# First input projection with high and low activations as one 512-column moving operand

### What does this kernel compute?

```
h = rmsnorm(x, norm_mix_g[l])
proj = h @ w_in[l]                       # 2048 -> 4096
u = proj[..., :POOL_WIDTH]               # 1024 columns, pooling branch
qkv = proj[..., POOL_WIDTH:].reshape(B, S, 3, N_HEADS, HEAD_DIM)
y_pool = rmsnorm(pool_mixer(u, pool_w[l], pool_scale[l]), pool_out_norm_g[l])
y_attn = rmsnorm(dilated_attention(qkv[:, :, 0], qkv[:, :, 1], qkv[:, :, 2], slopes), attn_out_norm_g[l])
x = x + jnp.concatenate([y_pool, y_attn], axis=-1) @ w_out[l]
```

### Which lines change?

Chunks 4, 3, 5, 1 and 0 (the positions 2 to 6 in the order) are computed in halves of 256 output columns. For each weight tile one matmul has the high and the low activations, 2 x 256 columns, as its moving operand, so that high x high collects in columns 0 to 255 of a bank and high x low in columns 256 to 511; a second matmul with the low weights and the 256 high columns is added to the first half. The host lays the weights of these chunks out so that a unit has 512 input features and 256 output columns. Each half has a set of banks of its own for four units. When it is done, ScalarE copies the second halves of the banks to SBUF, and VectorE adds the first halves to them and scales the sum. Chunk 6 changes places with chunk 4, the numbers of the bank uses (slots) grow from 8 to 13, and all later ones shift by them.

```diff
-H_IN, H_OUT, H_MLP, H_IN2, H_GATE, H_OUT2, H_FFN = 0, 4, 8, 48, 58, 74, 76
+H_IN, H_OUT, H_MLP, H_IN2, H_GATE, H_OUT2, H_FFN = 0, 7, 11, 51, 61, 77, 79
...
-IN_ORDER = (2, 4, 6, 3, 5, 1, 0, 7)
+IN_ORDER = (2, 6, 4, 3, 5, 1, 0, 7)
 POOL_ORDER = (2, 3, 0, 1)
+IN_WIDE = (2, 3, 4, 5, 6)
+IN_SLOT = {}
+_slot = 0
+for _p in range(8):
+    IN_SLOT[_p] = _slot
+    _slot += 2 if _p in IN_WIDE else 1
+IN_END = [IN_SLOT[_p] + (1 if _p in IN_WIDE else 0) for _p in range(8)]
...
+def in_drained(slot):
+
+    return H_IN + slot // 2 + 2
...
+        def wide_first(p, between):
+
+
+            for q in range(UA):
+                i, k0 = IN_SLOT[p] + q // (UA // 2), WIDE_K * q % KT
+                if q % (UA // 2) == 0:
+                    pe.wait_ge(drained[i % 2], in_drained(i) - 1)
+                pe.wait_ge(sem["lo_ready"], R_IN * 8 + UA * p + q + 1)
+                wh, wl = (flat(w[:, q % LEAD]).rearrange("p (k n) -> p k n", k=WIDE_K) for w in (w_hi, w_lo))
+                for f in range(2):
+                    o, cols = SETS[i % 2][f], slice(f * P, (f + 1) * P)
+                    for k in range(WIDE_K):
+                        mm(o[:], wh[:, k, cols], flat(hop[:, k0 + k]), start=k0 + k == 0, stop=False)
+                        m = mm(o[:, 0:S], wl[:, k, cols], hop_hi[:, k0 + k], start=False, stop=k0 + k == KT - 1)
+                m.then_inc(sem["unit_done"], 1)
+                between(UA * p + q)
...
         for p in range(1, 8):
-            (token_chunk if IN_ORDER[p] >= 6 else chunk)(R_IN, UA * p, H_IN + p // 2, p % 2, between=first_mixer)
+            if p in IN_WIDE:
+                wide_first(p, first_mixer)
+            else:
+                token_chunk(R_IN, UA * p, H_IN + IN_SLOT[p] // 2, IN_SLOT[p] % 2, between=first_mixer)
...
+        def first_lo(j):
+
+            p, q = j // UA, j % UA
+            if p not in IN_WIDE or q % (UA // 2) != UA // 2 - 1:
+                return
+            half_chunk = q // (UA // 2)
+            act.wait_ge(sem["unit_done"], R_IN * 8 + j + 1)
+            for f in range(2):
+                m = copy(T(4 * IN_ORDER[p] + 2 * half_chunk + f), SETS[(IN_SLOT[p] + half_chunk) % 2][f][:, S:2 * S])
+            m.then_inc(sem["in_lo"], 1)
...
+        def scaled_half(p, half_chunk):
+
+            s = (IN_SLOT[p] + half_chunk) % 2
+            o = T(4 * IN_ORDER[p] + 2 * half_chunk, 2)
+            dve.wait_ge(sem["in_lo"], 2 * IN_WIDE.index(p) + half_chunk + 1)
+            for f in range(2):
+                m = V.tensor_tensor(o[:, f], SETS[s][f][:, 0:S], o[:, f], ALU.add)
+            then(m)
+            V.tensor_tensor(o, o, by_token(inv0, 2), ALU.mult).then_inc(drained[s], 1)
...
             if j == 63:
                 scaled_chunk(7)
+                dve.sem_inc(drained[1], 1)
             if j >= LEAD:
                 split(R_IN, j + LEAD)
-            if j % UA == UA - 1 and 0 < j // UA < 7:
-                scaled_chunk(j // UA)
+            if j // UA in IN_WIDE and j % (UA // 2) == UA // 2 - 1:
+                scaled_half(j // UA, j % UA // (UA // 2))
+            if j == 2 * UA - 1:
+                scaled_chunk(1)
...
-            p = IN_ORDER.index(g // 2)
-            pool.wait_ge(drained[p % 2], H_IN + p // 2 + 2)
+            slot = IN_SLOT[IN_ORDER.index(g // 2)] + g % 2
+            pool.wait_ge(drained[slot % 2], in_drained(slot))
```

More of the change, by code:

```diff
@@ L237, in wide_columns, with wide_first_columns @@
     return np.stack(cols).reshape(len(WIDE), UA, P, UK, COLS)
+def wide_first_columns(inputs):
+    w = np.reshape(inputs["w_in"], (D, -1))
+    cols = [w[:, IN_ORDER[p] * COLS:(IN_ORDER[p] + 1) * COLS].reshape(UA // 2, WIDE_K, P, 2, WIDE_COLS).transpose(3, 0, 2, 1, 4)
+            for p in IN_WIDE]
+    return np.stack(cols).reshape(len(IN_WIDE), UA, P, UK, COLS)
 def shape_constants():
@@ L285, with two_blocks @@
 s_y_psum s_y s_z s_glu_psum s_glu glu_in x_normed x_parked x_back op_hi sig_free merged_hi merged_ready res_ready stored
-wide_lo gate_rows_in gate_bias merged_turned merged_kept half_added half_gained act_chain dve_chain pool_chain scratch_out rows_ready inverse_ready cleared""".split()
-def two_blocks(nc, a, consts, columns, x_by_dim, s5_in, s5_blocks, small_in, wide_in2, out):
+wide_lo gate_rows_in gate_bias in_lo merged_turned merged_kept half_added half_gained act_chain dve_chain pool_chain scratch_out rows_ready inverse_ready cleared""".split()
+def two_blocks(nc, a, consts, columns, x_by_dim, s5_in, s5_blocks, small_in, wide_in1, wide_in2, out):
     ctx = ExitStack()
@@ L528, in _ @@
                 c = IN_ORDER[4 * g + j // UA]
-                load(R_IN + 4 * g, j, w_in[j % UA, :, :, c * COLS:(c + 1) * COLS])
+                p = 4 * g + j // UA
+                load(R_IN + 4 * g, j, wide_in1[IN_WIDE.index(p), j % UA] if p in IN_WIDE else w_in[j % UA, :, :, c * COLS:(c + 1) * COLS])
                 if g == 0 and 5 <= j < 9:
@@ L789, in stored @@
         def stored(p):
-            pe.wait_ge(drained[p % 2], H_IN + p // 2 + 2)
+            pe.wait_ge(drained[IN_END[p] % 2], in_drained(IN_END[p]))
         def pool_product(groups, banks):
@@ L1430, in _ @@
                 split(R_IN, j + LEAD)
+            first_lo(j)
             first_mixer(j)
@@ L2172, in scaled_chunk @@
         def scaled_chunk(p):
+            s = IN_SLOT[p] % 2
             dve.wait_ge(sem["unit_done"], R_IN * 8 + UA * (p + 1))
@@ L2177, in scaled_chunk @@
                     m = V.tensor_scalar(T(4 * IN_ORDER[p], 4)[:, :, t * P:(t + 1) * P],
-                                        SETS[p % 2][t][:].rearrange("p (h d) -> p h d", h=4), inverse(SUM_X, t), None, ALU.mult)
-                m.then_inc(drained[p % 2], 1)
+                                        SETS[s][t][:].rearrange("p (h d) -> p h d", h=4), inverse(SUM_X, t), None, ALU.mult)
+                m.then_inc(drained[s], 1)
                 return
             for b in range(2):
-                m = V.tensor_tensor(T(4 * IN_ORDER[p] + 2 * b, 2), halves(SETS[p % 2][b][:]), by_token(inv0, 2), ALU.mult)
-            m.then_inc(drained[p % 2], 1)
+                m = V.tensor_tensor(T(4 * IN_ORDER[p] + 2 * b, 2), halves(SETS[s][b][:]), by_token(inv0, 2), ALU.mult)
+            m.then_inc(drained[s], 1)
+        def scaled_half(p, half_chunk):
[6 more added lines that the diff above has]
+            V.tensor_tensor(o, o, by_token(inv0, 2), ALU.mult).then_inc(drained[s], 1)
         DT, MAG, THR, SIN, HALF, COS, RE, IM, DEN, FRE, FIM, T0, T1, K = range(14)
@@ L3259 @@
                     ("in_s5_blocks", s5_in_blocks(inputs)), ("in_small_columns", small_columns(inputs)),
-                    ("in_wide_columns", wide_columns(inputs))):
+                    ("in_wide_first", wide_first_columns(inputs)), ("in_wide_columns", wide_columns(inputs))):
         arrays[name] = np.ascontiguousarray(v)
@@ L3264 @@
     two_blocks(nc, aps, consts, laid_out["in_columns"], laid_out["in_x_by_dim"], laid_out["in_s5"],
-               laid_out["in_s5_blocks"], laid_out["in_small_columns"], laid_out["in_wide_columns"], out)
+               laid_out["in_s5_blocks"], laid_out["in_small_columns"], laid_out["in_wide_first"], laid_out["in_wide_columns"], out)
     r = run_bass_kernel_spmd(nc, [arrays], core_ids=[0])
```

### Where does the old version spend its time?

One profiled execution on the slowest core, in us unless ns is written; L12 is line 12 of the kernel. 1 busy time (PEld: TensorE's weight loads), 2 busy tenths in 40 slices (PEclk: granted clock), 3 DMA queues, 4 the chain that ended last, 5 costly groups with the idle time before them and its releaser, 6 DMA issues.

```text
span 2601.1 us, 35126 instructions
## 1 busy us (share of the span) xinstructions
PE 2566.4 (99%) x12360; PEld 2143.4 (82%) x12360; DVE 2024.1 (78%) x2572; ACT 1361.2 (52%) x1774; POOL 284.1 (11%) x312
## 2 busy tenths in 40 slices
PE   9999999999999999999999999999999999999998
PEld 8998888888888887888888777888788888888887
DVE  5888788888888889776686888787866666666798
ACT  6445565656565656555556444444544444444444
POOL 0021051424232000071000000000000000000000
PEclk9999999999999999999999999999999999999999
DMA  9667788888788886756555766789566666666785
GB/s 316 227 212 243 236 272 270 267 272 293 263 268 280 288 268 214 268 172 220 175 165 176 251 227 210 243 302 322 182 202 193 193 193 192 193 193 193 258 298 188
DMA packets 283628, 611.09 MB, mean 235 GB/s; under 512 B 19932, under 2 KB 21152, under 8 KB 281600
## 3 DMA queue, kind: packets, MB, share of 16 engines
q1 hardware_dynamic: 279104, 583.54, 68.5%
q0 software_dynamic: 4416, 26.13, 2.8%
HBM read 599.08 MB, written 11.29 MB: 235 GB/s over the span
## 4 chain that ended last, share of the span: by engine, by line
PE 90%; DVE 5%; ACT 2%; issue 2%; DMA 1%; DVEq 0%; SPq 0%; ACTq 0%
PE ps L636 89%; DVE w_lo L1989 1%; DVE arena L1984 1%; ACT w_hi L1273 1%; DMA w_raw<-in_w_gate 1%; DVE hid_lo_part L2345 0%; DMA w_raw<-in_w_in 0%; PE ps L756 0%; PE ps L777 0%; DVE arena L2742 0%; DVE x L2004 0%; ACT arena L1273 0%; DVE arena L3005 0%; DVE w_lo L2491 0%; PE ps L1197 0%
## 5 line engine op out<-in xcount | busy, mean ns | idle before, releaser
L1273 ACT ACTIVATE w_hi<-w_raw 128x1024 fp32r<-128x1024 f32 (+1 forms) x898 | 948.3, 1057 | 1152.7 <-PE ps L636 1041.3
L1989 DVE TENSOR_TENSOR w_lo<-w_raw,w_hi 128x1024 fp32r<-128x1024 f32 x809 | 1008.8, 1249 | 467.0 <-ACT w_hi L1273 463.2
L636 PE MATMUL ps<-w_hi,hop_part 128*128 128x512 f32 x4264 | 1333.9, 391 | 2.5 <-DVE hop_part L2391 1.2
L636 PEld LDWEIGHTS ps<-w_hi,hop_part 128*128 128x128 f32 x4264 | 800.5, 188 | 176.2 <-issue 6.7
L636 PE MATMUL ps<-w_lo,hop_part 128*128 128x512 f32 x2132 | 829.7, 389 | 0.0
L636 PEld LDWEIGHTS ps<-w_lo,hop_part 128*128 128x128 f32 x2132 | 400.4, 188 | 81.5
L636 PE MATMUL ps<-w_hi,hid_hi_part 128*128 128x512 f32 x992 | 387.6, 391 | 5.8 <-DVE hid_lo_part L2345 5.8
L636 PE MATMUL ps<-w_hi,hid_lo_part 128*128 128x512 f32 x992 | 386.0, 389 | 0.0
L636 PE MATMUL ps<-w_lo,hid_hi_part 128*128 128x512 f32 x992 | 386.0, 389 | 0.0
L636 PE MATMUL ps<-hop_part,w_hi 128*128 128x256 f32 (+1 forms) x1312 | 273.7, 331 | 5.9 <-DVE hop_part L1984 5.9
L1984 DVE SCALAR_TENSOR_TENSOR arena<-arena,cs 128x768 f32<-128x768 f32 x240 | 259.6, 1082 | 0.3
(11 more groups left out here) (320 smaller groups left out, 1430.9 us busy)
## 6 DMA issues: line engine op xcount, KB each, us to landing
arena<-in_ada_w SPq DMA_DIRECT2D x256, 384.0 KB, 5.2
w_raw<-in_ffn_w_in SPq DMA_DIRECT2D x176, 512.0 KB, 4.5
w_raw<-in_w_up SPq DMA_DIRECT2D x128, 512.0 KB, 4.4
w_raw<-in_w_down SPq DMA_DIRECT2D x128, 512.0 KB, 5.0
w_raw<-in_w_gate SPq DMA_DIRECT2D x128, 512.0 KB, 4.2
w_raw<-in_ffn_w_out SPq DMA_DIRECT2D x88, 512.0 KB, 4.6
w_raw<-in_w_in SPq DMA_DIRECT2D x87, 512.0 KB, 4.2
w_raw<-in_w_out SPq DMA_DIRECT2D x64, 512.0 KB, 5.3
```

Source lines behind the costliest of these rows:

```text
L636: return nc.tensor.matmul(o, w, r, start=start, stop=stop, skip_group_check=True)
L1273: return nc.scalar.activation(o, i, ACT.Copy, scale=scale)
L1989: V.tensor_tensor(w_lo[:, j % LEAD, :, 0:cols], w_raw[:, j % RAW, :, 0:cols], w_hi[:, j % LEAD, :, 0:cols].bitcast(F32), ALU.subtract).the ...
```

### What were the times without the change?

| | before |
|---|---|
| time, median of 3 (lowest to highest) | 2603.35 us (2602.87 to 2606.58) |
| span of the profiled execution | 2601.1 us |
| TensorE busy over the span | 2566.4 us, 99% |
| VectorE busy over the span | 2024.1 us, 78% |
| ScalarE busy over the span | 1361.2 us, 52% |
| TensorE idle from 0 to 260 us | 5.9 us, once, at the start |
| VectorE busy from 125 to 148 us | 21.51 of 23 us |
| VectorE busy from 148 to 163 us | 12.56 of 15 us |
| VectorE busy from 163 to 185 us | 21.68 of 22 us |
| TensorE busy, granted clock from 2590 us to the end | 1.41 of 11 us, 0.76 |

### Faster or slower?

The edit hardly moved the run time (+0.36%).

The changed kernel takes 2612.63 us (median of 5, 2611.09 to 2613.04), the kernel before 2603.25 us (median of 5). The ratio is 1.0036, with a 95% interval of 1.0025 to 1.0047: slower, by 9.4 us. The profiled span grew from 2601.1 to 2611.2 us, by 10.1.

What follows compares the result with a forecast made beforehand. The prediction took TensorE to bound the stretch from 6 to 260 us. Its terms, -3.6 + 4 + 8 + 1, gave about +9 us, so 2612 us, 8 times in 10 between 2606 and 2617.

Steps and rivals of the forecast that it cites:

- The bubble: Start of the output product: its first group waits for bank set 0 until VectorE scales chunk 7; about +8 us.
- The clock: After the idle stretch at the output product's start: TensorE's clock may drop to half; +1 us, an estimate.
- The gain of the wide form: First projection: forty units change form, each saving TensorE 0.09 us; -3.6 us in all.
- the model unit: Wide unit of the second projection, same columns in 16 matmuls, 2.79 us, taken as the length of the changed units.
- VectorE taking the gain back: First projection: about 1.6 us more VectorE work per wide chunk makes TensorE wait; +4 us, net 0 to +1 by unit 54.

### Why was the prediction right?

The kernel became slower by 9.4 us because the output product waited 7.63 us for a bank set, and then ran its first matmuls at half clock, 2.0 us more. The change's odd number of bank uses, 13, put the last chunk of the projection into the set that the next product needs first. With one chunk narrow again, so that there are 12, that wait was gone and the kernel took 2601.51 us, no measurable difference to the kernel before.

1. The bubble. The prediction traced the slot numbers, saw that the first output group would need the set of the last chunk, and read from the old trace when VectorE scaled that chunk: about 8 us after the product began. It measured 7.63 us. Before, this late scaling had cost nothing, because nobody needed its banks; the change altered not its time but who waits for it. With the scaling moved ahead of the low halves of four tiles of the output product's operand, the wait fell to 2.50 us and the time to 2605.77 us. In the changed kernel those four low halves took 5.22 us and the four before them 1.58. GpSimd made three additions in SBUF meanwhile, from 210.09 to 215.20; the first three low halves each ended 0.28 us after one of these, and the fourth, behind them all, took 0.47 us. The Trainium skill ("SBUF — State Buffer", section "SBUF: two separate sides") says that VectorE and GpSimd share a port pair that one instruction holds to its end; the trace agrees by those three ends, but no run here took GpSimd's work away. By estimate, from 5.22 and 1.58, about 3.6 of the 7.63 us come from this.

2. The clock. The prediction allowed 1 us. It measured 2.0: with TensorE kept busy through the gap by matmuls that nobody reads, the granted clock stayed at 1.00 instead of 0.50, the first eleven matmuls took 2.64 us instead of 4.68, and the kernel 2610.44 us in one run. The Trainium skill ("TensorE: Matmul & The Clock Gate", section "What's actually happening") says that the slow level of 1.2 GHz is the default and that activity lifts it to 2.4; the rows at 0.50 and 1.00 are these two levels. The price is not a fixed one: behind the same idle time (7.64 us) the first 14 matmuls took 5.91 us with VectorE's adds left out and 4.62 with the matmuls of a unit in another order, against 5.38 in the changed kernel and 3.32 with TensorE kept busy. So a single execution paid between 1.3 and 2.6 us.

3. The gain of the wide form. The prediction took 0.09 us a unit, 3.6 us in all, from narrow units of 2.89 us and wide units of the second projection of 2.79 (the difference of the two rows is 0.10). It came out at about 2.7 us, or 0.07 a unit: 2.2 in the last four wide chunks, which without VectorE's adds took 100.31 us where the narrow form took 102.55, and 0.4 in the first wide chunk, 23.64 us against 24.06 with that chunk narrow again. The step that was mis-sized is the model unit. It does its eight 512-column matmuls in one run and the 256-column ones after, while the change takes turns; in the model's order the units here took 2.79 us as well, and the five wide chunks about 0.5 us less. The rest of the missing 0.9 us stays open.

4. VectorE taking the gain back. The prediction gave VectorE 1.6 us more work in each wide chunk, 4 us of TensorE's time lost to that, and a projection that ends 0 to 1 us later. The extra work was 1.7 us a chunk (four adds of 0.42 and two multiplies of 0.69 for two of 0.68), and the projection ended 0.46 us later. But the adds cost TensorE only 1.7 us, mostly in two waits of 0.97 and 0.40 us for the probabilities of two heads: without them the last four wide chunks took 100.31 us instead of 101.98. The other part the prediction did not have. It comes from the second and third chunks, which took 1.1 us more than before although the wide one among them gained 0.4, so about 1.5 us were lost there. After the exchange of two chunks the second is one with stationary activations, whose units take 2.72 us where the narrow ones take 2.89, and one of its units waited 0.8 us for the low part of its weights. The wide form does not make that wait, since it comes before the first wide unit. That the exchange makes it is likely and not shown: in the profiles of the other runs it was between nothing and 1.0 us, and no run undid the exchange alone.

The terms were -3.6, +4, +8 and +1, and came out near -2.7, +3.2 (1.7 for VectorE's adds, 1.5 around the exchange), +7.6 and +2.0. The bubble, three quarters of the loss, was foreseen in cause and size. That the sum came within 1 us is in part luck: the gain and the clock came out 0.9 and 1.0 us to the slow side, the other two 0.8 and 0.4 us to the fast side.

### What carries over to other kernels?

When a change alters how often two alternating buffers are used, count to the end of the stage: an odd count shifts the next stage to the buffer that has just been filled, and a release that was late and free becomes the critical path. Look in the trace of before for when that release is made, not for whether anyone waited for it, and for what stands ahead of it on the engine that makes it. Where TensorE is the bound, price an idle stretch as its length plus the matmuls that follow at half clock, and check that the engine which feeds it has room before counting a gain on TensorE.

### What did the runs show of the hardware?

A short gap was enough for the clock to fall: after 2.50 us of idle time (and matmuls at full pace ahead of it) eight matmuls took 3.46 us instead of 1.8, with a mean granted clock of 0.72 in the six microseconds around them. The changed kernel's waits of 0.40, 0.78 and 0.97 us left it at 1.00.

VectorE's instructions for the low halves, which read two operands in SBUF, took 0.48 us each without GpSimd; beside its three additions they took 2.56, 1.48 and 0.94 us, and each ended 0.28 us after one of these. The scaling, which reads PSUM, took 1.40 us both beside GpSimd's work (with the scaling moved ahead) and without it.

And the same 16 matmuls of a wide unit take 2.79 us as eight long and then eight short ones, but in turns 2.83 us in some chunks and 2.78 in others; why, no run shows.
